# Feature-major input of layer 1 by DMA transposes, an eighth PSUM bank, and two buffer and load rules

## The diff under test

The eight TensorE transposes and the ScalarE copy from PSUM are replaced, for each chunk, by one transposing DMA on SyncE's queue, from `p2b` straight into `xT`; the halo mask, which was the scale of that copy, moves to the copy into `p2b`. The bank of `pT` becomes an eighth bank of the common pool. In group 0 of the A phase every unit, and not the first alone, uses two places for `ua`. In unit 2 the twelve loads of the next w_out are issued two at a time from the third A group on, where one was issued at each step from the first.

```diff
-        ps = [... nc.psum_tensor("ps%d" % i, [128, 512], F32) ... for i in range(7)]
-        pT_t = st.enter_context(nc.psum_tensor("pT", [128, 8, 128], BF16))
+        ps = [... nc.psum_tensor("ps%d" % i, [128, 512], F32) ... for i in range(8)]
...
         def new_ua(u, g):
-            i = rot("ua0", 2) if (u, g) == (0, 0) else rot("ua", 3)
+            i = rot("ua0", 2) if g == 0 else rot("ua", 3)
             return take((Z_UA, Z_UA + 2056, Z_UB)[i], F32, 514, 2)
...
-                f = act(p2b_t[0:n, pp, :], Rt, AF.Copy, Rr, [R_p2b[pp]])
+                if xi is None:
+                    f = act(p2b_t[0:n, pp, :], Rt, AF.Identity, Rr + [R_aux], [R_p2b[pp]], scale=aux_t[0:n, 0:1])
+                else:
+                    f = act(p2b_t[0:n, pp, :], Rt, AF.Copy, Rr, [R_p2b[pp]])
...
-                yield lambda: tr[0] == tr_in[0]
-                tr_in[0] += 1
-                for k in range(8):
-                    o = P.add("pe", lambda e, k=k: e.transpose(out=pT_t[:, k, 0:n], in_=p2b_t[0:n, pp, k * 128:(k + 1) * 128],
-                                                               identity=idb_t[0:n, 0:n]),
-                              reads=[R_p2b[pp], R_idb], writes=[R_pT] if k in (0, 7) else [], cost=0.06)
-                yield o.fin
...
-                if xi is None:
-                    act(dst, pT_t[:, :, 0:n], AF.Identity, [R_pT, R_aux], xw, scale=aux_t[:, 0:1], psum=True)
-                else:
-                    act(dst, pT_t[:, :, 0:n], AF.Copy, [R_pT], xw, psum=True)
+                P.add("sp", lambda e: e.dma_start_transpose(out=dst, in_=p2b_t[0:n, pp, :]), reads=[R_p2b[pp]],
+                      writes=[r for b in blocks(tok, n) for r in R_xT[b]], dma=True, cost=1.5, land=1.0)
...
-                    elif u == 2:
-                        load_wo(li, nt * g + t)
+                    elif u == 2 and g >= 2:
+                        load_wo(li, 2 * (nt * (g - 2) + t))
+                        load_wo(li, 2 * (nt * (g - 2) + t) + 1)
```

More of the change, by code:

```diff
@@ L308, in build_nc @@
     lnbc_d = nc.dram_tensor("lnbc", [NL, 128, 2048], F32, kind="ExternalInput").ap()
-    ident_d = nc.dram_tensor("ident", [128, 128], F32, kind="ExternalInput").ap()
     w4_d = nc.dram_tensor("w4", [NL, 128, 128], F32, kind="ExternalInput").ap()
@@ L357, in build_nc @@
         lnbc_t = sb("lnbc_s", [128, 2, 1024], F32)
-        idb_t = sb("idb", [128, 128], BF16)
         ones_t = sb("ones", [128, 128], BF16)
@@ L373, in build_nc @@
         mem_t = sb("mem", [128, Z_END // 4], F32)
-        ps = [st.enter_context(nc.psum_tensor("ps%d" % i, [128, 512], F32)) for i in range(7)]
-        pT_t = st.enter_context(nc.psum_tensor("pT", [128, 8, 128], BF16))
+        ps = [st.enter_context(nc.psum_tensor("ps%d" % i, [128, 512], F32)) for i in range(8)]
         def mk(name, n):
@@ L386, in build_nc @@
         R_w4, R_pw, R_par, R_bsc = mk("w4", 2), mk("pw", 2), mk("par", 2), mk("bsc", 2)
-        R_dm, R_lnbc, R_idb, R_ones, R_aux, R_corr, R_cnt, R_eps, R_pT = (
-            Res("dm"), Res("lnbc"), Res("idb"), Res("ones"), Res("aux"), Res("corr"), Res("cnt"), Res("eps"), Res("pT"))
+        R_dm, R_lnbc, R_ones, R_aux, R_corr, R_cnt, R_eps = (
+            Res("dm"), Res("lnbc"), Res("ones"), Res("aux"), Res("corr"), Res("cnt"), Res("eps"))
         R_tA, R_tB, R_tC = mk("tA", 4), mk("tB", 4), mk("tC", 4)
         R_st, R_mv, R_sd, R_p2b = mk("st", 2), mk("mv", 2), mk("sd", 2), mk("p2b", 2)
-        R_ps = mk("ps", 7)
+        R_ps = mk("ps", 8)
         R_ini = mk("ini", 2)
@@ L434, in free @@
                 self.busy = False
-        banks = [Bank(i) for i in range(7)]
+        banks = [Bank(i) for i in range(8)]
         def pick():
@@ L1023, in build_nc @@
         tr = [0]
-        tr_in = [0]
         def p2_chunk(s, final):
@@ L1145, in chain @@
                 dst = xT_t[:, 8 * a:8 * (a + w)].rearrange("p (k t) -> p k t", k=8)[:, :, tok - a:tok - a + n]
-                xw = [r for b in blocks(tok, n) for r in R_xT[b]]
-                if xi is None:
-                    act(dst, pT_t[:, :, 0:n], AF.Identity, [R_pT, R_aux], xw, scale=aux_t[:, 0:1], psum=True)
-                else:
-                    act(dst, pT_t[:, :, 0:n], AF.Copy, [R_pT], xw, psum=True)
+                P.add("sp", lambda e: e.dma_start_transpose(out=dst, in_=p2b_t[0:n, pp, :]), reads=[R_p2b[pp]],
+                      writes=[r for b in blocks(tok, n) for r in R_xT[b]], dma=True, cost=1.5, land=1.0)
                 tr[0] += 1
@@ L1201, in late_loads @@
             spload(par_t[:, 1].rearrange("p g c -> p (g c)"), par_d[1], [R_par[1]])
-            P.add("pool", lambda e: e.dma_start(out=idb_t[:], in_=ident_d), writes=[R_idb], dma=True, cost=0.6, land=0.2)
             corr()
@@ L1319, in _prep_weights @@
     return dict(w4=w4.reshape(NL, 128, 128), dmask=dmask, w_in_r=w_in_r, w_out_r=w_out_r, pool_w_r=pool_w_r,
-                params=params.reshape(NL, 128, 4 * NPAR), lnbc=lnbc,
-                ident=np.eye(128, dtype=np.float32))
+                params=params.reshape(NL, 128, 4 * NPAR), lnbc=lnbc)
 def _shard_x(x):
```

## The program it belongs to

```python
h = jnp.einsum("btd,de->bte", x, w_in)              # 1024 -> 4608
a_bg, a_cg, a_v, a_z, b_v, b_g, b_z, c_u, c_z = jnp.split(h, splits, axis=-1)
y_a = a_bg * causal_depthwise_conv(a_cg * a_v, conv_a_w, conv_a_b) * silu(a_z)        # width 3
u_b = causal_depthwise_conv(b_v * sigmoid(b_g), conv_b_w, conv_b_b)                   # width 31
y_b = silu(layer_norm(u_b, ln_b_g, ln_b_b)) * silu(b_z)
p   = einsum("btgc,gcd->btgd", multiscale_causal_pool(c_u), pool_w) + pool_b          # windows 2, 4, 8, 16
y_c = p.reshape(bsz, t, 512) * pool_scale * silu(c_z)
out = einsum("bte,ed->btd", concatenate([y_a, y_b, y_c], -1), w_out)                  # 1536 -> 1024
x   = layer_norm(DEEPNORM_ALPHA * x + out, ln_g, ln_b)
```

## The kernel as it stood

| | |
|---|---|
| time, median of 3 | 808.9 us |
| profiled execution | 809.2 us, span of its slowest core (core 3) 807.7 us |
| spans of the other cores | 802.9 to 804.6 us |
| TensorE matmul busy, core 3 | 785.7 us (97%) |
| VectorE, ScalarE, GpSimd busy | 491.6, 394.7, 305.3 us |
| mean granted TensorE clock, core 3; cores 0, 1, 2 | 0.992; 0.992, 0.995, 0.995 |
| DMA queues, share of the 16 engines' time | GpSimd's 46.8%, SyncE's 18.7% |

### Profiler output for the unedited kernel

How to read it: one execution, slowest core, us unless ns; L and a number is a source line. 1 busy time by engine, 2 the same in 40 slices (tenths; PEclk the granted TensorE clock), 3 DMA queues, 4 the chain that set the end, 5 groups by cost and what they waited for, 6 DMA issues and landing times.

```text
span 807.7 us, 16527 instructions; the slowest of 8 cores (802.9 to 807.7 us)
## 1 busy us (share of the span) xinstructions
PE 785.7 (97%) x5379; PEld 416.7 (52%) x5379; DVE 491.6 (61%) x767; ACT 394.7 (49%) x646; POOL 305.3 (38%) x380
## 2 busy tenths in 40 slices
PE   7999999999999999999999989999999999999994
PEld 6566666654444444445555546666444444444442
DVE  1232368976565588456655638966556554897467
ACT  1222476554545785354555558435434347544431
POOL 4120168662100156347111017745601112773294
PEclk9999999999999999999999989999999999999998
DMA  8988789989666753754675669895557766532023
GB/s 119 164 150 162 175 113 159 156 118 195 157 140 164 176 120 53 93 75 80 154 160 123 171 139 182 120 143 80 81 147 165 179 155 192 88 53 40 1 87 122
DMA packets 59315, 104.04 MB, mean 129 GB/s; under 512 B 7232, under 2 KB 28224, under 8 KB 58720
## 3 DMA queue, kind: packets, MB, share of 16 engines
q0 software_dynamic: 29088, 61.26, 46.8%
q1 hardware_dynamic: 30144, 41.72, 18.7%
HBM read 116.52 MB, written 16.78 MB: 165 GB/s over the span
## 4 chain that ended last, share of the span: by engine, by line
PE 80%; DVE 7%; issue 4%; DMA 4%; ACT 2%; POOL 1%; SPq 0%; DVEq 0%; ACTq 0%; POOLq 0%
PE ps L555 49%; PE ps L1047 21%; PE ps L708 7%; DMA wrg<-w_in_r 3%; DVE mem L590 2%; DVE mem L585 2%; ACT mem L581 2%; DVE mem L772 1%; DMA mem<-mem 1%; PE pT L1139 1%; PE ps L947 1%; DVE mem L927 1%; PE ps L752 1%; PE ps L738 1%; DVE xT L590 1%
## 5 line engine op out<-in xcount | busy, mean ns | idle before, releaser
L555 PE MATMUL ps<-xT,wrg 128*128 128x384 bf16 (+6 forms) x2816 | 520.4, 340 | 4.8 <-ACT mem L581 3.7
L555 PEld LDWEIGHTS ps<-xT,wrg 128*128 128x128 bf16 x2816 | 272.3, 98 | 231.9 <-issue 17.9
L581 ACT ACTIVATE mem<-ps 128x512 f32<-128x512 f32 (+12 forms) x284 | 131.8, 485 | 173.7 <-PE ps L555 130.0
L1047 PE MATMUL ps<-wo,yb 128*128 128x512 bf16 (+1 forms) x792 | 184.3, 379 | 0.1
L585 POOL TENSOR_TENSOR yb<-mem 128x384 bf16<-128x384 f32 (+3 forms) x120 | 127.7, 1069 | 136.8 <-ACT mem L581 63.2
L496 POOL DMA_DIRECT2D wrg<-w_in_r x144 | 80.3, 560 | 205.5 <-PE ps L555 114.6
L1047 PEld LDWEIGHTS ps<-wo,yb 128*128 128x128 bf16 (+1 forms) x792 | 77.1, 98 | 89.9 <-issue 2.2
L581 ACT ACT_TABLE_LOAD x70 | 89.8, 1283 | 55.5 <-DVE mv L1085 42.0
L581 ACT ACTIVATE mem<-mem,par 128x384 f32<-128x384 f32 (+3 forms) x80 | 57.6, 728 | 80.2 <-DVE mem L585 74.8
L590 DVE SCALAR_TENSOR_TENSOR Rb<-Rb,ps 128x512 f32<-128x512 f32 (+1 forms) x60 | 41.1, 685 | 80.2 <-PE ps L1047 80.2
L590 DVE SCALAR_TENSOR_TENSOR mem<-mem,par 128x384 f32<-128x384 f32 (+3 forms) x80 | 65.2, 815 | 15.4 <-ACT mem L581 11.2
(11 more groups left out here) (61 smaller groups left out, 411.6 us busy)
## 6 DMA issues: line engine op xcount, KB each, us to landing
wrg<-w_in_r POOLq DMA_DIRECT2D x144, 256.0 KB, 6.2
mem<-mem SPq DMA_DIRECT2D x64, 135.0 KB, 3.5
Rb<-xin SPq DMA_DIRECT2D x16, 512.0 KB, 6.6
x1s<-Rb POOLq DMA_DIRECT2D x16, 512.0 KB, 3.7
Rb<-x1s SPq DMA_DIRECT2D x13, 512.0 KB, 5.4
mem<-mem SPq DMA_DIRECT2D x64, 103.0 KB, 5.6
wo<-w_out_r POOLq DMA_DIRECT2D x24, 256.0 KB, 8.7
out<-Rb POOLq DMA_DIRECT2D x8, 512.0 KB, 3.4
```

The source lines that it names most:

```text
L555: o = P.add("pe", lambda e, kk=kk: e.matmul(bk.ap[:, 0:N], lhsT=wrg_t[:, s, kk, :], rhs=xT(kk, tok0, N), start=(kk == 0), stop=(kk == 7)), ...
L581: return P.add("act", lambda e: e.activation(out=out, in_=in_, func=func, **kw), reads=reads, writes=writes, cost=cost).fin
L1047: o = P.add("pe", lambda e: e.matmul(Po.ap[0:n, :], lhsT=yb_t[:, ec, off:off + n], rhs=wo_t[:, ec, h * 512:(h + 1) * 512], start=(idx == 0 ...
```

## Measured

Run time went down by 1.4%.

The changed kernel takes 797.2 us (median of 4 runs, 796.8 to 797.9) against 808.8 us before (median of 4 runs, 807.7 to 809.3, of which 808.9 us is the median of the first three): a ratio of 0.9857, 95% interval 0.9843 to 0.9870. All comparisons here leave out executions in which one die ran at a lower clock. The experiments were run in two later sets, in which the kernel before took 810.6 and 811.6 us, so ratios are formed within a set; the changed kernel itself was not run again in them.

What follows compares the result with a forecast made beforehand. TensorE, busy for 97% of core 3's span, was taken to bound the kernel. 808.9 - 7.3 (transposes) - 7.2 (wait and clock) = 794.4 us; with about 2.5 us given back, 797 us, range 792 to 807 us.

Steps and rivals of the forecast that it cites:

- The transposes, 7.3 us: On TensorE: eight transposes cost 0.45 us a chunk; removing them for 16 full chunks and the halo chunk saves about 7.3 us.
- The wait in unit 2, 3.7 us and 3.5 us of clock: Unit 2, core 3: TensorE's 3.74 us stand behind ScalarE's eviction and about 3.5 us of lost clock go, up to 7.2 us.
- The loss to the transposing DMAs, 2.5 us: SyncE's queue: 17 transposing DMAs of 256 KB between the unfolds mostly fit, but not everywhere; about 2.5 us given back.
- Two places and later loads remove the wait: Unit 2: the third `ua` place lies over `ub`, still read by an unfolding DMA; two places and moved w_out loads end the wait.
- The way to the other side, 1.5 us lost at each of 17 transposes: SyncE's queue: each transpose delays the unfold behind it, TensorE stands 25 us in all, about 820 us; chance of slower 0.15.
- The eighth bank counted as nothing: PSUM banks: the added eighth bank gains nothing, since TensorE hardly waits for banks.

## Review

### Why the prediction was right

The prediction was 797 us, by two gains and one loss: 7.3 us for the transposes that leave TensorE, 7.2 us for a wait in unit 2 and the clock lost beside it, less 2.5 us for unfolds that the new DMAs make late. The kernel went from 808.8 to 797.2 us (ratio 0.9857, interval 0.9843 to 0.9870). The main cause is that TensorE, which is busy nearly all the time, no longer does the 136 transposes: from the last pool matmul of unit 0 to that of unit 1 every one of the eight cores is 3.87 us shorter (nine chunks). The eight chunks of unit 2 are worth 3.6 us more: on six cores unit 2 is that much shorter than in the kernel before with only the two `ua` places and the later w_out loads put in. The second cause is a wait of 1.6 to 3.7 us in unit 2 that is gone on every core, and on two cores the clock lost beside it.

**The transposes, 7.3 us: right.** The estimate took 0.45 us for eight transposes from the distance between starts, not from the 219 ns that a single transpose shows, since consecutive ones overlap. Nine chunks measured 3.87 us, or 0.43 us each with the small one among them. In unit 1 nothing is given back.

**The wait in unit 2, 3.7 us and 3.5 us of clock: right in kind, 0.7 us too large for core 3, and too large for the kernel.** With two places for `ua` in group 0 and the later w_out loads put into the kernel before, and nothing else, the kernel took 802.8 us; core 3 was 6.5 us shorter in unit 2 and the other cores 2.0 to 4.0 us. The 3.5 us came from the mean clock of a stretch in which TensorE also stood, so a part was counted twice. On core 3 before the change the granted clock is already low in the last 1.40 us of the wait, when there was nothing to slow down (windows: length; busy us of PE, PEld, DVE, ACT, POOL; clock; DMA share; GB/s):

```profile
479.90:481.30 1.40, 0.00 (x0) 0.01 (x1) 0.06 (x1) 0.51 (x2) 0.00 (x0) 0.51 0.22 90
481.30:486.80 5.50, 5.48 (x41) 2.24 (x42) 5.13 (x9) 4.94 (x9) 2.37 (x4) 0.50 0.24 95
```

The 5.5 us of work at 0.50 cost 2.7 us, and with the wait of 3.74 us that makes the 6.5 us. The time is that of the slowest core, and core 3 was the slowest in the one profiled execution because its wait and its loss of clock were the largest. Its own span went from 807.7 to 792.5 us, 15.2 us; units 1 and 2 make 13.9 us of that, beside a sum of 14.5, and 1.1 us lie in unit 0, where nothing was forecast. The core that is slowest after the change, core 7, went from 803.5 to 795.0 us, 8.5 us.

**The loss to the transposing DMAs, 2.5 us: the step that failed, and its sum came out by luck.** It stood for unfolds that come late here and there. In unit 1 nothing of the kind happens: every core shows the full 3.87 us. In unit 2 the convolution is held up by a late unfold on cores 6 and 7 alone, for 1.1 and 0.3 us. What makes 797 of 794 us is the step from core 3, for which the sum was made, to the slowest of eight: after the change core 3 takes 792.5 us and core 7 795.0 us, and 1.9 of these 2.5 us lie in unit 0, which the change hardly touches.

**Two places and later loads remove the wait: right, and for different reasons.** The wait has two conditions: an unfold that lands late, and a buffer over its source that makes ScalarE wait for it. The longest landing of the last unfolds of the B phase in unit 2, by core, in one profiled execution of each kernel:

| | w_out loads beside the unfold | w_out loads later |
|---|---|---|
| transposes on TensorE | 8.4 to 10.4 us (kernel before) | 5.8 to 7.2 us (kernel before with two places and later loads) |
| transposing DMAs | 9.3 to 16.0 us (with the old places and loads) | 5.9 to 10.1 us (as changed) |

While the transposes were on TensorE, either of the two (two places in group 0, or the later loads) removed the wait behind ScalarE: two places alone took the kernel to 0.990, as both together did, and later loads alone to 0.995, with 2.3 us lost at another place in unit 1. With the transposing DMAs the later loads are what counts. Without them four runs of the changed kernel took 798.6 to 806.6 us, and TensorE waited for the unfold itself, at the convolution, up to 3.4 us on a core. With the third place for `ua` allowed again the changed kernel took 796.9 us: ScalarE waited 1.9 to 3.9 us, and TensorE went on with matmuls that it had queued. So the two are not extras. The transposing DMAs alone, without either and with seven banks, gave 0.992 (0.990 to 0.994), because the late unfold cost TensorE 2.6 to 9.6 us in unit 2.

**The way to the other side, 1.5 us lost at each of 17 transposes: did not happen.** The mechanism exists, but at one place, the last unfold of unit 2; it cost 1.1 us at most in the changed kernel, and more only with w_out loads beside it.

**The eighth bank counted as nothing: right.** With seven banks the changed kernel took 795.5 to 795.6 us. Only with the third place for `ua` allowed again, and on one core, did TensorE run on by about 0.9 us in a way that seven banks had not allowed.

The 2.3 us that the later loads alone cost in unit 1 come from one VectorE instruction, which took 5.02 us where it had taken 2.16 us, while GpSimd ran three instructions; why its place among them shifted is open.

### What to carry to other kernels

On an engine that is busy all the time, the price of an instruction is the distance between starts, and taking it away pays in full if what replaces it has its own slack: ask which transfer is next to it, who waits for that transfer, and how many microseconds of queued work lie between. A wait seen on one profiled core is worth what the slowest of all cores gains, so read it on every core before adding it up. Read lost clock from the stretch in which the engine worked, not from one that holds the wait too: otherwise the wait is counted twice. When work moves to DMA, look for other transfers issued within a few microseconds of the same deadline and move those that have time.

### What the runs showed of the hardware

On core 7 a 128x1024 bf16 transpose within SBUF by DMA held its issuing engine for 1.35 to 2.49 us and landed 4.1 to 10.9 us after its issue (median 5.7), and the 17 transposes came with 17,040 more packets of under 512 bytes. The surprise was the neighbour: with the transposing DMAs alone, four unfolds of some 0.6 us of issue each, behind one transpose and among two w_out and two w_in loads of 256 KB each, took 14.4 to 16.0 us to land on one core, and on that core the view gives the DMA engines a busy share of 1.04 over the 25 us around. With the w_out loads moved away, in the changed kernel, such unfolds landed within 5.9 to 10.1 us by core.

The clock did not follow the length of a wait: before the change core 2 stood for 2.8 us and shows a granted clock of 1.00 over the 35 us around, core 0 stood for 2.3 us and shows 0.95. With the later loads alone TensorE stood 2.13 us at one place on all eight cores, and behind it the granted clock fell to 0.50 on three of them and stayed at 1.00 on the others.

A VectorE TENSOR_TENSOR on 128x512 that takes 0.69 us where GpSimd is idle took 2.16 us before the change and 5.02 us with the later loads alone, with GpSimd's TENSOR_TENSOR beside it in both.
